# The reciprocal of the softmax sums ahead of the odd unit's scores, and the second half's statistics inside the first three query tiles of layer 2

### What does this kernel compute?

```python
def mixer_layer(x, mod, ..., ctx=None, rope=None):          # DEPTH = 2 layers, then one last rmsnorm
    shift, scale, gate = jnp.split(mod, 3, axis=-1)
    h = rmsnorm(x, g_norm) * (1.0 + scale[:, None]) + shift[:, None]
    u = h @ w_in                                            # 1024 -> 2816
    cq, ckv_raw, kr, g_mla, px, g_pool, cb, cc, ch, g_conv = jnp.split(u, offs, axis=-1)
    q = (rmsnorm(cq, g_q) @ w_uq).reshape(B, L, 4, 192)
    ...
    attn = mla_attention(q_nope, q_rope, k_nope, kr_all, v)
    ...
    mixed = jnp.concatenate([silu(g_mla) * attn, silu(g_pool) * pool, silu(g_conv) * conv], axis=-1)
    y = x + gate[:, None] * (mixed @ w_out)

def mla_attention(...):                                     # one block of 128 queries of one head
    s = (q_nope @ k_nope.T + q_rope @ k_rope.T) * ATTN_SCALE
    p = softmax(s)                                          # over 1536 keys
    return p @ v
```

### What does the change do?

In attention, DVE's reciprocal of pair (u - 3) / 2 is issued ahead of the score copy of the odd unit u, and no longer behind it. At the start of layer 2's input stage, PE's eight matmuls of the second half's statistics stand behind the fourth feature block of the three joint query tiles, and no longer behind the eighth. DVE's order there stays: the copies of query tiles 0 and 1, then the eight xn.

```diff
@@ stage_steps, l > 0
-        steps = [("win", "cq", 0, 0), ("xst", 1), ("win", "cq", 1, 0), ("xn", 1)]
+        steps = [("win", "cq", 0, 0), ("win", "cq", 1, 0), ("xn", 1)]
@@ win_together(l, half), PE: inside the loop over the feature blocks k
                         if k == 7:
                             ins.then_inc(sig("pe_win", ("cq", l, idx, half), ("win used", l, 0)), 1)
+                    if k == 3:
+                        xstat(l, 1)
@@ stage(l), PE
-                    elif step[0] == "xst":
-                        xstat(l, step[1])
@@ attention(l), DVE
                 for u in range(NU):
+                    if u > 2 and u % 2 == 1:
+                        reciprocal(l, (u - 3) // 2)
                     scores_out(l, u)
                     if u == 5:
                         ramp_pieces_out(l)
-                    if u > 2 and u % 2 == 1:
-                        reciprocal(l, (u - 3) // 2)
                     if u >= 8 and u % 2 == 0:
                         finish(l, (u - 8) // 2)
```

### What does the profiler show before the change?

One profiled execution on the slowest core, in us unless ns is written; L12 is line 12 of the kernel. 1 busy time (PEld: TensorE's weight loads), 2 busy tenths in 40 slices (PEclk: granted clock), 3 DMA queues, 4 the chain that ended last, 5 costly groups with the idle time before them and its releaser, 6 DMA issues.

```text
span 464.5 us, 9281 instructions; the slowest of 8 cores (462.5 to 464.5 us)
## 1 busy us (share of the span) xinstructions
PE 424.1 (91%) x2996; PEld 224.6 (48%) x2996; DVE 317.4 (68%) x515; ACT 248.5 (53%) x385; POOL 98.4 (21%) x195
## 2 busy tenths in 40 slices
PE   0659999999999899999999899999999899999992
PEld 0224454645454355555544344744443455556582
DVE  2347507858766999996446616648866999995477
ACT  0710029451327888895346867131328988883452
POOL 0740020421624022222402000000504122222000
PEclk9969999999999999999999999999999999999998
DMA  7999999999599999999497974174493999999037
GB/s 197 231 169 170 173 184 160 168 166 199 92 163 161 144 191 209 185 189 192 84 159 135 151 138 80 26 190 66 73 162 55 170 193 187 201 187 155 1 117 247
DMA packets 120495, 71.07 MB, mean 153 GB/s; under 512 B 104576, under 2 KB 108672, under 8 KB 118784
## 3 DMA queue, kind: packets, MB, share of 16 engines
q0 software_dynamic: 11760, 32.38, 43.4%
q1 hardware_dynamic: 108256, 38.05, 41.7%
q10 hardware_dynamic: 432, 0.04, 0.1%
HBM read 69.54 MB, written 6.82 MB: 164 GB/s over the span
## 4 chain that ended last, share of the span: by engine, by line
PE 60%; ACT 14%; DVE 9%; issue 9%; DMA 6%; SPq 0%; POOL 0%; DVEq 0%; ACTq 0%; POOLq 0%
PE psS L490 20%; ACT work L886 8%; PE psS L674 8%; PE psO L490 5%; DVE work L1221 3%; DMA work<-w_mod 3%; PE psS L568 3%; PE psO L661 3%; PE psS L614 3%; DMA xT_s<-xT 2%; ACT hT L886 2%; PE psS L431 2%; PE psS L534 2%; PE psS L628 2%; PE psS L346 2%
## 5 line engine op out<-in xcount | busy, mean ns | idle before, releaser
L1221 DVE CUSTOM_DVE_ANT_1 work<-psS,maskb_s 128x1536 f32<-128x1536 f32 x64 | 112.0, 1752 | 11.2 <-PE psS L614 5.6
L490 PE MATMUL psS<-hT,ring 128*128 128x512 bf16 x440 | 104.1, 383 | 1.6 <-ACT hT L806 1.2
L886 ACT ACTIVATE work<-work,lowest 128x1536 bf16<-128x1536 f32 x52 | 81.7, 1571 | 10.9 <-DVE lowest L1221 10.4
L490 PEld LDWEIGHTS psS<-hT,ring 128*128 128x128 bf16 x440 | 42.4, 99 | 52.8 <-issue 5.7
L614 PE MATMUL psS<-knT,qnT 128*128 128x512 bf16 x192 | 51.9, 380 | 1.0 <-DVE lowest L1221 1.0
L674 PE MATMUL psS<-mixT,ring 128*128 128x512 bf16 x184 | 41.3, 379 | 0.0
L628 PE MATMUL psS<-krall,qrT 64*128 64x512 bf16 x192 | 34.2, 380 | 6.7 <-DVE lowest L1221 6.7
L661 PE MATMUL psO<-work,hT 128*128 128x256 bf16 x288 | 35.4, 273 | 0.8 <-ACT work L893 0.8
L843 ACT ACTIVATE mixT<-psS,bias 128x512 bf16<-128x512 f32 x13 | 8.4, 690 | 50.0 <-DVE bias L982 41.9
L1464 POOL TENSOR_TENSOR work<-work,mixT 128x256 f32<-128x256 f32 x32 | 21.5, 671 | 57.5 <-ACT work L893 51.5
L1246 DVE SCALAR_TENSOR_TENSOR xT_s<-psS,modT,xT_s 128x512 f32<-128x512 f32 x23 | 17.3, 751 | 22.7 <-PE psS L674 22.6
(11 more groups left out here) (198 smaller groups left out, 680.0 us busy)
## 6 DMA issues: line engine op xcount, KB each, us to landing
ring<-w_in POOLq DMA_DIRECT2D x9, 1024.0 KB, 16.3
work<-w_mod POOLq DMA_DIRECT2D x27, 256.0 KB, 10.3
xT_s<-xT SPq DMA_DIRECT2D x8, 512.0 KB, 10.5
ring<-w_out POOLq DMA_DIRECT2D x4, 1024.0 KB, 11.2
mslot<-w_mod POOLq DMA_DIRECT2D x13, 256.0 KB, 12.8
ring<-w_in POOLq DMA_DIRECT2D x4, 512.0 KB, 11.7
ckvT_out<-work SPq DMA_DIRECT2D x4, 512.0 KB, 4.9
yT<-xT_s SPq DMA_DIRECT2D x4, 512.0 KB, 3.6
```

The source lines that it names most:

```text
L490: ins = e.matmul(psG[b], slot[:, k * w + off:k * w + off + 128], hT[:, k, hsl(half)], start=(k == 0), stop=(k == 7))
L886: e.activation(out=prob[u % 5], in_=ssb[u % 2], func=AF.Exp, scale=-1.0, bias=lowest[:, u % 4:u % 4 + 1], accum_out=sums[:, u % 4:u % 4 + ...
L1221: e.tensor_tensor_reduce(out=ssb[u % 2].rearrange("p (a b) -> p a b", a=6), in0=psS[u % 2][:, :].rearrange("p (a b) -> p a b", a=6), in1=m ...
```

### What were the times without the change?

| | |
|---|---|
| time, median of 3 runs (lowest to highest) | 467.04 us (466.14 to 467.38) |
| the profiled execution: its time, its span | 466.06 us, 464.5 us |
| spans of the 8 cores | 462.5 to 464.5 us |
| busy share of the span | PE 91%, DVE 68%, ACT 53%, POOL 21% |
| L1221 on DVE, 64 units | 112.0 us, 1752 ns each |
| L886 on ACT, 52 and 12 units | 81.7 and 18.9 us, 1571 and 1573 ns each |
| PE idle before L628 until DVE's L1221 has read | 6.7 us in 17 waits |
| 175 to 195 us (attention, layer 1): PE, DVE, ACT busy | 19.47, 18.87, 17.55 of 20.00 us |
| 252.0 to 264.4 us (start of layer 2's input stage): PE, DVE, ACT busy | 11.07, 6.87, 8.57 of 12.40 us |
| 264.4 to 284 us: PE, DVE, ACT busy | 19.60, 6.85, 14.97 of 19.60 us |
| 284 to 344 us: PE busy | 60.00 of 60.00 us |

### What was predicted before the run?

Bounds: the second half's h at layer 2's start, and attention's two-pair loop of PE and DVE. Statistics -1.8 us and reciprocal -0.9 us sum to -2.7 us: 464.3 us, between 463.0 and 466.2.

### What happened to the run time?

Change in run time: -0.35%.

After the change the kernel takes 465.02 us (median of 20 runs), before it took 466.93 us (median of 20 runs beside them). The ratio is 0.9965, 95% interval 0.9953 to 0.9977: faster by 0.35%, 1.6 us (1.1 to 2.2). Forecast were 464.3 us, 463.0 to 466.2.

What follows compares the result with a forecast made beforehand.

Steps and rivals of the forecast that it cites:

- the statistics moved forward at layer 2's start: Layer 2's start: root ready at 254.9 instead of 257.69, query copies end near 255.85, xn 1.8 us earlier: -1.8 us.
- the reciprocal moved ahead of the odd unit's score copy: Attention, both layers: the two-pair loop loses 0.08 us each time, some 12 times: -0.9 us; other pairs merely change places.
- The step that failed: Layer 2's joint query tiles: statistics done at about 252.2, mostly in time in which PE waited for h.
- The way to slower: Attention: odd copies free scores 0.16 us later, PE waits; 26 pairs +4.2, less 1.8: 469.4 us; slower by over 0.3% 0.05.

### Why was the prediction right in direction and high in size?

The forecast was -2.7 us: -1.8 for the statistics moved forward at layer 2's start, -0.9 for the reciprocal moved ahead of the odd unit's score copy. Measured: -1.9 us by the medians (466.93 to 465.02), -1.6 (-1.1 to -2.2) by the ratio and -2.1 by the mean of the cores' spans. The cause is both moves: with the statistics alone the mean core span falls by 1.18 us, with the reciprocal alone by 0.89, with both by 2.08.

**The statistics: right mechanism, the term sized at 1.8 instead of 1.16 us.** The statistics are eight matmuls over the squares of the second half; ACT makes the reciprocal root from them, and xn is DVE's multiplication by that root. The change put them into the middle of 24 matmuls for three query tiles that are computed jointly. The prediction saw that ACT and DVE waited for the statistics, and that after the change DVE's two query copies would stand ahead of xn and set its start. Both are so: with xn put ahead of those copies as well, it starts 6.22 us behind the first joint matmul and not 7.95, and the stage is 1.0 us shorter. The step that failed is the sentence that the statistics would run mostly in time in which PE waited for h, the modulated input that the joint matmuls read. It left this row of the kernel before (timeline of PE) out of account:

```profile
248.58 5.71 PE L506 MATMUL psS<-hT,ring 128*128 128x512 bf16 x24
```

PE comes to the joint query tiles late, when the residuals' matmuls are done, and by then most of h is there. In the kernel after, the first 12 joint matmuls start at 250.69 and the statistics at 253.28: 2.59 / 12 = 0.216 us each, with no gap. The eight statistics matmuls follow at once, and then the other 12 from 255.00. Before, the 24 took from 248.58 to the statistics' start at 254.13, 5.55 us, and without a gap they need 24 x 0.216 = 5.18: PE had waited for 0.37 us in all, near the end. So of the eight (8 x 0.216 = 1.73 us) only 0.37 fill gaps, and the rest pushes the last joint matmuls back. The copies, which need those, start 6.74 us behind the first joint matmul (257.43 - 250.69) and not 5.38 (253.96 - 248.58): 1.36 us later, where the prediction had 0.6. (By its own figures, statistics done at 252.2 and 2.6 us of matmuls behind them, it would have been 254.8 and 0.8, not 254.55 and 0.6.) The granted clock was 1.00 in that stretch, the level of 2.4 GHz. The 0.216 us is what the Trainium skill has for a stream at that level ("TensorE: Matmul & The Clock Gate", section "Wait — 56ns, not 53.3ns?": 215.7 ns from start to start at 512 columns).

The stage became shorter by what PE waited less. Ahead of the second half's first query tile it waits for the second half's h. Core 0 before, PE's waits for h from 246 to 270 us:

```profile
PE psS L490 <- ACT hT L806: 1.2, 4, 0.3
```

and core 0 after:

```profile
PE psS L490 <- ACT hT L806: 0.7, 2, 0.3
```

From start to start, four matmuls of that tile came 1.83 us late in all before (0.36 and three times 0.49), and after the change 1.03 (0.05 and twice 0.49): 0.80 us less, and with the 0.37 us of gaps filled 1.17. With xn ahead of the copies as well, no such wait is left.

That xn waits behind copies whose data come later is an engine working its program in order. "PSUM — Partial Sum Buffer", section "Engine vs sequencer instructions", of the Trainium skill has the queues of ScalarE, VectorE and GpSimd as strict first in, first out; the trace agrees: the root is ready at 256.74, DVE stands idle for 4.38 us before the copies, and xn begins at 258.64.

**The reciprocal: right mechanism, 1.1 us measured where 0.9 was forecast.** A pair is two units of attention, one even and one odd, with one reciprocal of their softmax sums. The prediction said that only in every second pair does the reciprocal stand on the loop between PE and DVE, since there DVE waits 0.38 us for PE's scores ahead of the odd copy and then has the reciprocal between the two copies. From the score copy of unit 8 to the first output matmul, layers 1 and 2 took 48.16 and 48.22 us before. With the reciprocal ahead only in those pairs they take 47.56 and 47.71 us; ahead only in the other pairs 48.17 and 48.21. With all ahead they take 47.53 and 47.76: 0.63 + 0.46 = 1.1 us on a core where nothing else holds attention up. The loop of four units went from 8.03 to 7.90 us in most of its turns, 0.13 where the prediction had 0.08. 0.08 of that is the step between the two copies of the pair in which DVE had waited, 1.76 to 1.68; the other 0.05 lies between that even copy and the odd copy of the next such pair. There the copy has one wait less to look at, since the reciprocal has already waited for the exponential; that this is the 0.05 is argued, not tried.

**The way to slower did not come.** It had DVE without room ahead of the odd copy, so that each reciprocal delayed that copy by 0.16 us and PE waited for it. In the pairs where DVE hadn't waited, the odd copy does start later (2.21 us behind the even one and not 2.00), and the next even copy comes sooner by 0.11 (1.68 and not 1.79). But PE's only wait for DVE in a loop is for the even copy of the other pairs, before and after, and it became shorter by 0.21 us: from start to start the two matmuls around it stood 0.64 us apart before and 0.43 after. For the delayed odd copies PE waits in neither.

**What takes some of it back.** On a core where the DMA transposes keep up the stretches give -1.16 - 1.1 = -2.3 us, the mean of the cores only -2.1. In three of eight cores of the kernel after (1, 3 and 7) layer 1's attention took 47.10 to 47.13 us and not 45.89, which is 0.46 us in the mean of this profile. There ACT waits for the DMA transposes of earlier probabilities to free its buffer. The timeline of core 3 after:

```profile
201.57 3.45 SPq L1597 DMA_TRANSPOSE work<-hT  x1
...
203.59 1.58 ACT L886 ACTIVATE work<-work,lowest 128x1536 bf16<-128x1536 f32 x1 [1.46 <-DMA wq<-work]
...
205.44 0.17 DVE L1231 RECIPROCAL rec<-sums 128x2 f32<-128x2 f32 x1 [1.06 <-ACT work L886]
```

The issues of the transposes follow each other at about 1.9 us while they are behind, and a unit takes 1.97 us (2.01 before), so what they lose they hardly win back. In layer 1 no core lost 0.1 us or more whose largest distance from the end of the exponential to the transpose's issue was below 4.1 us; the three had 4.55 to 5.26. Such cores were always odd ones. Where attention was as slow as before there were three among 24 cores: none in the profile before, one (0.5 us) with the statistics alone, two (0.8 and 0.5) with the reciprocal ahead only where DVE had not waited. Where it was faster there were twelve among 32: three with the reciprocal alone, three after, two with xn ahead of the copies as well, four with the reciprocal ahead only where DVE had waited. That a faster attention makes them more frequent is suggested by these counts and not shown; it isn't needed for them. In layer 2 only one core lost time so, 0.24 us in the kernel before.

The time is that of the slowest core, and the cores of one profile reach the first score copy 2 to 7 us apart (slowest span minus mean span, median of the runs: 1.6 us before, 1.9 after). This is why the medians show 1.9 us where the mean of the cores shows 2.1, and why only the stretches show it sharply.

### What carries over to other kernels?

Before work is moved "into the gaps" of an engine, read the row of that engine in that very stretch: a matmul stream whose starts are 0.216 us apart has no gap, and what is put in its middle delays whoever needs its end by its full length, less what gaps there are behind it (here 1.36 us of 1.73). What an earlier start is worth is bounded by what the busiest engine still waits for it: with xn 1.73 us earlier, PE won only the 1.0 us that it had waited. When two engines alternate around a loop of two buffers, look for the operation that stands behind a wait and ahead of the next hand-over: a 0.16 us instruction moved to the other side of that wait was worth 0.13 us a turn, and in the pairs without a wait nothing. To judge 1 to 2 us in a kernel with independent cores, compare stretches of the traces and the mean of the cores' spans, since the slowest core is often the one that opened last (in four of these seven profiles).

### What did the runs show of the hardware?

DMA transposes issued near the fetch of an engine's instructions took longer: of the 569 transposes whose issue took over 2.3 us in the seven profiles (all cores, 64 each), 533 had a packet of the instruction queues starting within 0.6 us ahead of their issue or 1.9 us behind it; of the 3,015 shorter ones, 842 had. DMA answers of the kernel before, core 0, 190.8 to 194.8 us (one digit and one GB/s for each 0.1 us):

```profile
DMA  9999999999000000010000492999999999999999
GB/s 164 133 195 223 282 397 220 197 92 23 0 0 0 0 3 8 8 10 8 10 10 8 97 269 10 261 289 289 289 287 289 287 287 282 277 292 289 289 289 287
...
q8 instruction: 1, 0.02, 1.5%
```

```profile
191.43 3.21 SPq L1597 DMA_TRANSPOSE work<-hT  x1
```

One 16 KB packet of an instruction queue was fetched from 191.31 to 192.30. From 191.8 to 193.0 the DMA engines moved next to nothing, and the transpose issued at 191.43 took 3.21 us to issue and not 1.8. The Trainium skill, "Runtime: NRT & Kernel Launch", section "Instruction fetch mechanics", has each sequencer fetching its own instructions by DMA in blocks of 16 KB and calls the cost mostly hidden. The trace agrees in part: the packets of one instruction queue (q8) have 16,384 bytes, those of the other (q14) 8,192. In this kernel a longer issue costs nothing until the transposes are so far behind that ACT waits for them. Whether the fetch stops the transposes, or both wait for a third thing, was not tried.
